# A decoder step on one core: fewer chunks in the deep levels of a triangular inverse, and one wait of VectorE moved

## What was changed

At levels whose block size 2^n is 8 or more (n = 3, 4, 5) the three matmul steps, the copy and the masked writes run over chunks 0 to 3 instead of 0 to 4. And in `phase_mix` VectorE's wait for the three loads of `x2` stands behind the gating of the first group instead of ahead of it.

```diff
+def deep(n):
+    return NCH if 2 ** n < NL else NCH - 1
...
-                def each(bank, left, right, start, stop):
+                def each(bank, left, right, start, stop, chunks=NCH):
-                    for c in range(NCH):
+                    for c in range(chunks):
                         for h, r in enumerate(half):
                             m = nc.tensor.matmul(W[bank][r, c * C:(c + 1) * C], left(c, h), right(c, h),
-                                                 start=(start and c == 0), stop=(stop and c == NCH - 1),
+                                                 start=(start and c == 0), stop=(stop and c == chunks - 1),
...
-                    each(3, lambda c, h: abd[:, c, h, :], lambda c, h: inv[:, c, :], True, True).then_inc(t_z, 1)
+                    each(3, lambda c, h: abd[:, c, h, :], lambda c, h: inv[:, c, :], True, True, deep(n)).then_inc(t_z, 1)
...
-                        each(2, lambda c, h: invt[:, c, h, :], lambda c, h: zbd[:, c, h, :], True, True).then_inc(t_e, 1)
+                        each(2, lambda c, h: invt[:, c, h, :], lambda c, h: zbd[:, c, h, :], True, True, deep(n)
+                             ).then_inc(t_e, 1)
...
-                    each(0, lambda c, h: zbd[:, c, h, :], lambda c, h: invt[:, c, h, :], True, True).then_inc(t_et, 1)
+                    each(0, lambda c, h: zbd[:, c, h, :], lambda c, h: invt[:, c, h, :], True, True, deep(n)).then_inc(t_et, 1)
...
-                        m = nc.scalar.copy(zbd[r, :, h, :], cut(W[3][r, 0:T]))
+                        m = nc.scalar.copy(zbd[r, 0:deep(n), h, :], cut(W[3][r, 0:deep(n) * C]))
...
-                        put(inv[:, :, :], lvl_n[:, n, :], cut(W[2][:, 0:T])).then_inc(inv_ok, 1)
+                        put(inv[:, 0:deep(n), :], lvl_n[:, n, :], cut(W[2][:, 0:deep(n) * C]), deep(n)).then_inc(inv_ok, 1)
...
-                        m = put(invt[r, :, h, :], lvl_t[r, n, :], cut(W[0][r, 0:T]))
+                        m = put(invt[r, 0:deep(n), h, :], lvl_t[r, n, :], cut(W[0][r, 0:deep(n) * C]), deep(n))
...
-            ve.wait_ge(s_x, 48)
             ve.sem_inc(x2_ok, 1)
             gate(0)
+            ve.wait_ge(s_x, 48)
             with ve.Fori(1, 4) as g:
                 add(g - 1)
                 gate(g)
```

More of the change, by code:

```diff
@@ L1269, in pair, with put @@
                 ada_store(i, 0, o, last)
-                def put(dst, mask, src):
+                def put(dst, mask, src, chunks=NCH):
                     ve.sem_inc(past_ve, 1)
-                    nc_ = mask.unsqueeze(1).broadcast_to([mask.shape[0], NCH, C])
+                    nc_ = mask.unsqueeze(1).broadcast_to([mask.shape[0], chunks, C])
                     return nc.vector.copy_predicated(dst, nc_, src)
```

## The computation

```python
h = _ada_norm(x, norm1_g, sh_a, sc_a)
proj = einsum('bld,dp->blp', h, w_in)
y_pool, buf = _pool_mixer(proj[..., :1024], ...)
y_rwkv, S_fin, sh = _rwkv7(proj[..., 1024:], ...)      # 16 heads of 64, a recurrence over the tokens:
#   S_t = S_(t-1) * w_t + (S_(t-1) a_t) b_t + v_t k_t ;  y_t = S_t r_t
mix = einsum('blm,md->bld', concatenate([y_pool, y_rwkv], -1), w_out)
x = x + gt_a[:, None, :] * mix                          # gt_a: one row for each sequence
h2 = _ada_norm(x, norm2_g, sh_m, sc_m)
ff = _moe(h2, w_router, b_router, w_gate, w_up, w_down) # 16 experts, top 2, 64-row blocks here
y = _rmsnorm(x + gt_m[:, None, :] * ff, final_g)
```

## The kernel as it stood

| what | value |
|---|---|
| time, median of 3 runs (lowest to highest) | 1869.06 us (1867.63 to 1871.39) |
| profiled execution, its span | 1864.6 us (no other time of that execution is recorded) |
| mean granted TensorE clock | 0.980 |
| TensorE busy | 1759.8 us, 94% of the span |
| VectorE, ScalarE, GpSimd busy | 533.9, 329.2, 308.0 us |
| TensorE busy in 260 to 450 us (head pairs) | 189.78 of 190.00 us, clock 1.00 |
| TensorE waits for the weights w_up (experts) | 24.4 us in 13 waits |

### Its profile

The page is one execution under the profiler, slowest core; times in us unless marked ns, Lnnn a source line. Parts: engine busy times, 40 slices in busy tenths (PEclk is TensorE's granted clock), DMA queues, the critical chain, the costliest instruction groups (busy, mean ns, idle before and its releaser), DMA issues.

```text
span 1864.6 us, 28747 instructions
## 1 busy us (share of the span) xinstructions
PE 1759.8 (94%) x11581; PEld 916.9 (49%) x11581; DVE 533.9 (29%) x1224; ACT 329.2 (18%) x696; POOL 308.0 (17%) x475
## 2 busy tenths in 40 slices
PE   4799999999999998999899999999999999999996
PEld 1357655565555554775343443533535435354352
DVE  1225145545555562014211201112021120111204
ACT  2001123323332331103011010110101100011003
POOL 0020012202220212000000402204022040220401
PEclk8899999999999999999999999999999999999998
DMA  9985268555765673742499999999999999999993
GB/s 300 407 308 140 72 213 259 185 174 189 247 205 157 211 230 94 221 160 91 187 428 427 421 429 428 429 428 424 422 428 428 428 428 425 428 428 428 428 426 150
DMA packets 173849, 573.97 MB, mean 308 GB/s; under 512 B 11811, under 2 KB 103293, under 8 KB 148227
## 3 DMA queue, kind: packets, MB, share of 16 engines
q1 hardware_dynamic: 169582, 563.93, 78.0%
q0 software_dynamic: 3040, 5.90, 1.1%
q10 hardware_dynamic: 1175, 3.40, 0.7%
HBM read 567.78 MB, written 5.65 MB: 308 GB/s over the span
## 4 chain that ended last, share of the span: by engine, by line
PE 43%; DMA 7%; ACT 1%; issue 0%; DVE 0%; SPq 0%; DVEq 0%; ACTq 0%
PE PS L2001 19%; PE PS L2034 12%; DMA ring<-in_w_up 7%; PE PS L1437 5%; PE PS L1988 4%; PE PS L1978 1%; PE PS L2024 1%; PE PS L2059 1%; ACT xs L2069 0%; DVE x L2176 0%; ACT xs L2068 0%; SPq L1426 0%; DVE x L2194 0%; DVEq L1923 0%; ACT ysb L2086 0%
## 5 line engine op out<-in xcount | busy, mean ns | idle before, releaser
L2001 PE MATMUL PS<-ring,xt 128*64 128x512 f32 x2048 | 495.9, 607 | 25.2 <-DMA ring<-in_w_up 24.4
L2001 PEld LDWEIGHTS PS<-ring,xt 128*64 128x64 f32 x2048 | 198.8, 139 | 288.9 <-issue 243.1
L2034 PE MATMUL PS<-ring,att 128*64 128x512 f32 x1024 | 227.5, 593 | 0.0
L766 PE MATMUL PS<-ring 128*64 128x320 f32 x1344 | 219.2, 440 | 2.8 <-DMA ring<-in_w_in 2.8
L2234 POOL TENSOR_TENSOR x<-x,tmp 128x512 f32<-128x512 f32 (+1 forms) x84 | 106.4, 1267 | 603.4 <-DVE tmp L2129 603.4
L2034 PEld LDWEIGHTS PS<-ring,att 128*64 128x64 f32 x1024 | 116.8, 137 | 95.6 <-issue 58.3
L2140 DVE TENSOR_TENSOR sgt<-sgt,PS 64x1024 f32<-64x1024 f32 x16 | 19.4, 1213 | 427.4 <-ACT sgt L2075 427.4
L2129 DVE TENSOR_TENSOR tmp<-PS,catT 128x512 f32<-128x512 f32 (+1 forms) x84 | 57.8, 689 | 277.4 <-PE PS L1988 277.4
L1580 PE MATMUL PS<-catT,ring 128*128 128x320 f32 x384 | 107.3, 441 | 6.7 <-DVE gated_tile L1760 6.7
L766 PEld LDWEIGHTS PS<-ring 128*64 128x64 f32 x1344 | 82.2, 138 | 62.9 <-issue 25.1
L2075 ACT ACTIVATE sgt<-PS 64x1024 f32<-64x1024 f32 x16 | 16.3, 1017 | 539.3 <-PE PS L2001 539.3
(11 more groups left out here) (476 smaller groups left out, 1860.9 us busy)
## 6 DMA issues: line engine op xcount, KB each, us to landing
ring<-in_w_up SPq DMA_DIRECT2D x64, 2048.0 KB, 15.9
ring<-in_w_gate SPq DMA_DIRECT2D x64, 2048.0 KB, 12.5
ring<-in_w_down SPq DMA_DIRECT2D x64, 2048.0 KB, 15.7
ring<-in_w_ada SPq DMA_DIRECT2D x43, 2048.0 KB, 10.4
ring<-in_w_in SPq DMA_DIRECT2D x28, 1024.0 KB, 8.2
ring<-in_w_out SPq DMA_DIRECT2D x16, 1024.0 KB, 9.5
catT<-in_w_ada SPq DMA_DIRECT2D x5, 2048.0 KB, 11.5
ring<-in_w_in SPq DMA_DIRECT2D x1, 3072.0 KB, 21.3
```

The lines of the kernel that those rows point to most:

```text
L766: m = nc.tensor.matmul(PS[r, j, 0:T], wbuf[:, j, k, r], hT[:, k, :], start=(k == 0), stop=(k == KT - 1), skip_group_check=True)
L2001: m = nc.tensor.matmul(PS[C * g:C * g + C, c, :], xt[:, 4 * q + k, :], unit(2 * q + g, FE)[:, k, 512 * c:512 * c + 512], start=(q == 0 and ...
L2034: m = nc.tensor.matmul(PS[C * (c % 2):C * (c % 2) + C, 4 + c // 2, :], att[:, 2 * q + k, :], unit(u, D)[:, k, 512 * c:512 * c + 512], star ...
```

## Expected

TensorE was taken to bound both changed places; 7.7 (matmuls) + 1 (copies) + 6.7 (pause) + 2.8 (clock) = 18.2 us, and 1869.1 - 18.2 = 1850.9. It predicted 1851 us, range 1846 to 1857.

## On the chip

The kernel now needs 1.2% less time.

The changed kernel took 1847.55 us (median of 4 runs, 1843.27 to 1849.21), beside 1868.38 us for the kernel before (also a median of 4): a ratio of 0.9884, 95% interval 0.9867 to 0.9900, or 20.8 us less between the medians (by the interval 18.7 to 24.8 us). The profiled execution is the slowest of the four, 1849.21 us with a span of 1847.4 us, 17.2 us less than the span before. That sets a long execution beside a short one: in every other execution on record the time is 1.6 to 1.9 us above the span, so the one profiled before took about 1866.3 us (an estimate), less than any of the four times of that kernel, 1867.63 to 1871.39 us. The forecast was 1851 us.

What follows compares the result with a forecast made beforehand.

Steps and rivals of the forecast that it cites:

- The matmuls of the dropped chunk: Triangular levels 3 to 5 of the eight head pairs: 64 TensorE steps each 0.12 us shorter, 7.7 us gained.
- ScalarE's shorter copies: Deep levels of the head pairs: off the path, at most closing a small wait before zbd,invt, perhaps 1 us.
- VectorE's shorter masked writes: Deep levels of the head pairs: VectorE's shorter work lies off the path, with no gain of its own counted.
- The pause: Start of the output projection: moving VectorE's wait for the sample rows removes TensorE's whole standstill of 6.74 us.
- The clock after the pause: Next product of the output projection: without the pause's clock of 0.50 it takes 8.78 us, not 11.61, gaining 2.8 us.
- That all of it reaches the end: From the output projection through the experts: nothing is fixed in time, so the 18.2 us pass to the end undiminished.

## Afterwards

### Why the prediction was right, and which term was too small

The main cause of the measured gain of 20.8 us is work and waiting taken from TensorE's own path in two places: 9.98 us in the eight head pairs, and 9.7 us at the start of the output projection, read from the traces as the time between the same instructions. The forecast was 1851 us, 18.2 us less.

**The matmuls of the dropped chunk: right.** The forecast counted 64 matmul steps of about 0.12 us each, 7.7 us. With the matmuls alone cut to four chunks the pairs took 481.07 us instead of 488.56: 7.49 us, or 0.117 us a step. The fillers' total is the same in both kernels, so what a step no longer issues comes off the end of the pair as long as the fillers cover the waits between the steps; 7.49 us of the forecast 7.7 shows that here they nearly do.

**ScalarE's shorter copies: too small.** The forecast took a level to cost what TensorE issues, whatever the other engines save; it set the copies off the path and gave about 1 us at most for a small wait that they might close. They are worth 2.53 us: with the copies alone shortened, and every matmul kept, the pairs took 486.03 us instead of 488.56. Two copies end just ahead of the step that multiplies their result, and the eight filler records that cover them lasted 1.20 us until that step before and 1.09 us after. So each level held a wait of some 0.11 us, and the copies, 0.42 us each before and 0.37 us after, took 0.105 us of it away, 24 times (three levels in eight pairs). That is all by which two copies became shorter (2 x 0.053 us); whether still shorter ones would gain more was not tried. What hid the wait was a busy row: TensorE showed 189.78 of 190.00 us busy from 260 to 450 us. The rows of matmuls overlap (the filler's row ends at 450.52 us, after the start of the next step at 450.47), so 0.11 us without issue can hide in them; starts tell it, and so does the idle time of the weight loads ahead of that step, 0.50 us before and 0.39 us after. The Trainium skill, "Perfetto Trace Analysis", section "Identifying the Most-Contended Engine", says that matmul busy share is no good measure of how close TensorE is to its limit, because pipelined instructions look smaller in the trace. This trace agrees that the share misleads, with the 0.11 us a level that went without the share moving (189.81 us of the same window after), but here the row looked full where it held a wait. The share of the weight loads, one of the two measures that the page of the Trainium skill names instead, was 109.64 of those 190 us before and 109.41 after.

A copy of 64 elements less on each partition was 0.053 us shorter (medians 421 and 368 ns). The Trainium skill, "ScalarE: Activation LUTs", section "What ACT_TABLE_LOAD costs", gives 0.833 ns for each such element of an ACTIVATE, which makes 64 x 0.833 = 53 ns, an estimate. The trace agrees.

**VectorE's shorter masked writes: right to count nothing.** They were not run alone. The matmuls alone and the copies alone gave 7.49 + 2.53 = 10.02 us in the pairs, the whole change 9.98 us, so nothing is left for them.

**The pause: right.** VectorE's first gating waited 17.81 us for rows that only the later addition reads, and TensorE stood still 6.74 us behind it. With only that wait moved, the next product started 6.9 us earlier in its phase (4.05 instead of 10.95 us after the first) and no later product waited for a weight block; this part alone made the kernel 10.2 us faster between medians (ratio 0.9940, 0.9920 to 0.9959), 9.73 us by the trace. The forecast had the rows first read by the addition behind the next four products; it stands behind three, which changes nothing: in the trace after it starts at 756.56 us, and the load of those rows, begun at 722.69 us, took 9.7 us.

**The clock after the pause: right.** The product behind the pause took 11.61 us, its like elsewhere 8.78 us; the forecast put the 2.8 us to the granted clock, which had fallen to 0.50, the 1.2 GHz level, while TensorE stood still. With the pause filled by 12 matmuls that nothing reads, and the wait left where it was, the product started at the same microsecond (742.72) and took 8.69 us at a clock of 1.00. That the loads running beside it slowed it is refuted by the same run: the DMA moved up to 290 GB/s beside it there too. This run was 1865.09 us beside 1868.32 us (ratio 0.9977, 0.9968 to 0.9987). The Trainium skill, "TensorE: Matmul & The Clock Gate", section "What's actually happening", has the clock at half rate after an idle stretch and at full rate after a busy one. These traces agree in both directions, 0.50 after the pause of 6.74 us and 1.00 after the filled one; a stretch that doesn't fit it stands in the last section.

**That all of it reaches the end: right within the scatter.** 19.6 us were there when the projection was done (858.39 to 838.75 us). The profiled execution then lost 0.95 us on the way to the experts, because the clock fell at another moment: the gathering of the first expert's rows took 7.95 us of TensorE after (clock 0.83 from 870.4 to 880.4 us) and 6.25 us before (1.00), while the way from the transposes behind it to the experts took 2.05 us after (0.78) and 2.82 us before (0.53). It lost 1.5 us more in the experts, 1.1 us of it in longer busy time of TensorE at a clock of 0.98 in both; no row shows why. The forecast's 18.2 us lies 0.5 us below the interval of 18.7 to 24.8 us, and the traces' 19.7 us and the medians' 20.8 us lie in it: the 1.5 us that the forecast gave too little for the copies are what puts it outside. Of the 3.4 us between the forecast time and the measured one, 0.7 us is the kernel before (the forecast started from 1869.06 us, and 1868.38 us was measured beside the change), 1.5 us the copies, and the rest is within the scatter.

### What to carry to other kernels

Where an engine is packed with filler work, read the distance from start to start of its rows and compare equal fillers in different places; the filler that took 1.20 us in one place and 1.09 us in another contained a wait, whatever the busy share said, and shortening the work of the engine that ended it paid at once. A pause of TensorE can cost more than its length, here 2.8 us beyond 6.7: look at the granted clock behind it, and count the work at the lower clock as part of the pause. And place a wait at the first instruction that reads what is waited for, above all on an engine whose result another one is waiting for.

### What the runs showed that was not expected

Matmuls with 64 output columns did not always cost half of those with 128. In the pairs they write the two halves of the partitions in turn, and a record of 320 columns takes 0.135 us (four in 0.54 us). In a run in which 23 matmuls that nothing reads were put into TensorE's pause, all written to the same place on the partitions 64 to 127, their 46 records of the same shape took 12.53 us, 0.272 us each, as much as records with 128 output columns (32 in 8.69 us). Whether the one half or the one place made the difference was not tried.

The granted clock falls in the short, broken stretch of the router too, at moments that differ from trace to trace, and what that costs depends on what it meets. From the spreading of the gates to the gathering of the first expert's rows it took 31.70 us before and 31.72 us after, and 36.79 us in that run with 23 matmuls in the pause (1871.29 us), where the clock fell while TensorE turned rows. Windows of that kernel:

```profile
868.00:875.00 7.00, 6.44 (x26) 3.15 (x24) 4.64 (x6) 4.65 (x7) 0.00 (x0) 0.90 0.00 0
875.00:880.00 5.00, 5.00 (x18) 2.56 (x17) 2.28 (x4) 1.56 (x4) 0.00 (x0) 0.50 0.02 3
880.00:885.00 5.00, 5.00 (x28) 2.33 (x31) 2.38 (x4) 2.35 (x5) 0.00 (x0) 0.50 0.00 0
```

It is at 0.50 for two whole windows in which TensorE's row is busy throughout, with small transposes for the most part. With the moved wait alone the clock was 0.66 from 875 to 880 us, and the stretch took 31.74 us all the same. Why it fell at the one moment or the other was not tried.

The scatter of the times goes with the mean granted clock. Of 19 executions of the kernel before, the eight with 0.977 or 0.978 took 1867.64 to 1871.02 us and the ten with 0.980 or 0.981 took 1864.44 to 1867.58 us. A difference of 2 or 3 us between two single executions can therefore be the clock's, and what a change is worth is better read between the same instructions of the traces, or from many executions.
